# GpSimd makes the rests of the mixing and output weights in two instructions of four blocks each

## The chip, the cores and the metric

The kernel runs on one core of a Trainium2 chip. The metric is the device time of one execution in microseconds (us), the median of a few runs; lower is better. A profile of one further execution goes with it, with the start, the length and the releaser of each instruction. TensorE is PE there (its weight loads PEld), VectorE DVE, ScalarE ACT, GpSimd POOL and the queue that issues the loads SP.

## The reference, cut to what matters

One inference step of a decoder layer for 512 prompt tokens and 8 sample tokens, taken together as 520 columns, with 1024 channels:

    x <- LN1(alpha*x + 0.5*SwiGLU_1(x))
    z  = x @ w_in -> [C | B | h | p | g_a | g_p]
    y_a = B * conv3_causal(C * h)
    y_p = scale * blockdiag_linear(mean_trailing_w(p) - p)     windows 2/4/8/16, one per group
    m   = sigmoid(g_a) * y_a + sigmoid(g_p) * y_p
    x <- LN2(alpha*x + m @ w_out)
    x <- LN3(alpha*x + 0.5*SwiGLU_2(x))

All of it is fp32, and the matrix products are wanted to nearly that accuracy.

## The kernel before

**Products.** Every operand of a product is kept in two parts: the value rounded to the fast matmul type (the high part, `wh` or `xh`) and the rest, value minus high part (`wl` or `xl`). A product is then three matmuls for each 128x128 block and each half of the 520 columns: high times high, high times low, low times high (lines 1293 to 1295, or 1310 to 1313 for both halves at once).

**A weight's way.** A chunk of a weight is eight blocks of 128x128, that is 128 partitions by 1024 numbers (the second factor of a feed-forward layer comes in chunks of 12 or 10 blocks, the pooling weight in chunks of 2). SP loads it into `raw`, ScalarE rounds it into `wh` (`round_chunk`, its copies are all of line 605) and counts `hi_ready`, GpSimd subtracts (`split`, line 550) into `wl` and counts `lo_ready`, and TensorE waits until `lo_ready` has reached the chunk's number `lo_no` before it begins the product. The numbers are made when the program is written: `split_next` counts one for each chunk, in GpSimd's order. There are seven chunk places in `wh`, `wl` and `raw`, so weights are prepared up to about six chunks ahead; a place is free again when `w_used` has reached the number of the product that used it.

**Stages in order.** Feed-forward 1 (its weights are prepared in halves of four blocks by `split_pair`, line 559: three instructions for a pair, one behind the other), the second factor "down", LN1, the mixing of four groups with 48 chunks ("mix", 0 to 47), the output product with 8 chunks ("out"), LN2, feed-forward 2, LN3. The first four mixing chunks are prepared during the end of down (areas `mixed_hi`, `mixed_lo`, `mixed_raw`), the others from the end of LN1 on, and the last output chunk in an area of its own (`last_*`). GpSimd also makes the low part of x after each LayerNorm (`x_lo`, line 576).

**VectorE in the mixing.** For each group VectorE makes the pooled difference `q32` from the p product (lines 1193 to 1211: copies, window sums at line 1203, corrections at 1206 to 1211) and its low part `ql` (line 1216); TensorE's pooling product waits for it. Then, for each of two channel tiles, it makes u = C*h (lines 1224 to 1227), keeps its tail (1229, 1230), runs the three taps of the convolution over the prompt and the samples (line 1237 for the first tap, 1239 for the others) and multiplies by B (line 1243, out of PSUM), which counts `ya_made` and so frees a pair of PSUM banks; the next use of that pair is the product of chunk 6 in the first group. The sums by g_a and g_p follow (1246 to 1253), and the low part of m (line 1256, `m_ready`).

**Around LN2 and LN1.** Behind the last low part of m, VectorE scales x by alpha (line 1076), adds the first output tile (1085) and casts it (1087, `turn`); TensorE's shift sums (line 1397) wait for that cast. Near the end of down it adds tiles to x (line 1112) and sums them and their squares (lines 1101 and 1105; the squares are ScalarE's, lines 657 to 664).

Of the kernel before, what the change touches and what calls it, by code (L numbers as in the profile page):

```python
# [30 lines left out]
ALU = mybir.AluOpType  # L31
ACT = mybir.ActivationFunctionType
AX_X = mybir.AxisListType.X
F32 = mybir.dt.float32
# [21 lines left out]
def build(nc, x_prompt, x_sample, state_conv, state_pool, ln1_g, ln1_b, ffn1_wg, ffn1_wu, ffn1_wd,  # L56
# [12 lines left out]
    K = D // P  # L69
    HK = K // 2  # L70
# [7 lines left out]
    HELD = (12, KF - 12)  # L78
# [14 lines left out]
    with ExitStack() as ctx:  # L93
# [3 lines left out]
        def sem(name):  # L97
            return ctx.enter_context(nc.semaphore(name))
# [97 lines left out]
        def pair_tiles(ap, kk, h):  # L196

            return ap[:, 2 * kk:2 * kk + 2, h * H:(h + 1) * H]
# [24 lines left out]
        lo_ready = sem("lo_ready")  # L223
# [85 lines left out]
        for n in range(2):  # L309
# [18 lines left out]
            if n == 0:  # L328
                for c in range(12 * G):
                    counted("mix", c)  # L330
                for d in range(K):
# [7 lines left out]
        RING, FIRST, MIXED, SECOND, LAST = ((wh, wl, raw), (first_hi, first_lo, first_raw), (mixed_hi, mixed_lo, mixed_raw),  # L339
                                            (second_hi, second_lo, second_raw), (last_hi, last_lo, last_raw))  # L340
        area, slot, lands, free, landed, hi_no, lo_no = {}, {}, {}, {}, {}, {}, {}
        free_from = [0] * SLOTS
        landings = [0] * (SLOTS + 5)
        halves = [0, 0]
# [12 lines left out]

        def split_next(what):
            halves[0] += 1
            halves[1] += 1  # L360
            hi_no[what], lo_no[what] = halves

        def chunk_place(what, at, size):
            place(what, at, size, what)
            split_next(what)

        def open_place(what, j, where, free_after):
            area[what], slot[what] = where, 2 * j
            free[what] = free_after
            landing(what, SLOTS + (4 if where is LAST else j))  # L370
            split_next(what)
# [13 lines left out]
        for n in range(2):  # L385
# [10 lines left out]
            if n == 0:  # L396
# [2 lines left out]
                for d in range(K - 1):  # L399
                    chunk_place(("out", d), 2 * ((12 * G + d + 4) % 7), 2)  # L400
                open_place(("out", K - 1), 0, LAST, number[0, "down", 1, K - 1])

        def size_of(what):
            if what[0] == "mix" and what[1] % 12 == 4:
                return 2
            return HELD[what[2]] if what[1] == "down" else K

        def held(part, what):
            return area[what][part][:, slot[what] * HK:slot[what] * HK + size_of(what), :]

        HI, LO, RAW = 0, 1, 2
# [13 lines left out]
        def pair_no(n, f):  # L425
            return (KF - 2) * n + f - 1
# [108 lines left out]
        @block.gpsimd  # L535
        def _(pool):
            made = Signal(const_ready)
            made.on(nc.gpsimd.memset(ident[:], 0.0))
            pool.wait_ge(const_ready, 1)
            made.on(nc.gpsimd.affine_select(out=ident[:], in_=ident[:], compare_op=ALU.not_equal, fill=1.0,  # L540
                                            base=0, pattern=[[-1, P]], channel_multiplier=1))
            made.on(nc.gpsimd.memset(ones_mean[:], 1.0 / D))
            assert made.n == 3
            for i in range(max(POOL_WINDOWS) - 1):
                made.on(nc.gpsimd.memset(rcount[:, i:i + 1], 1.0 / (i + 1)))

            def split(what):

                pool.wait_ge(hi_ready, hi_no[what])
                nc.gpsimd.tensor_tensor(held(LO, what), held(RAW, what), held(HI, what).bitcast(F32),  # L550
                                        ALU.subtract).then_inc(lo_ready, 1)

            def split_pair(n, f):
                pool.wait_ge(hi_ready, hi_no[n, f])

                pool.wait_ge(t4_made, pair_no(n, f))
                for name in ("B11", "B21", "B22"):
                    s = slot[n, name, f]
                    nc.gpsimd.tensor_tensor(wl_slot[:, s, :], raw_slot[:, s, :], wh_slot[:, s, :].bitcast(F32),  # L559
                                            ALU.subtract).then_inc(lo_ready, 1)  # L560

            def split_ffn(n, f_first):
                for g, (f0, f1) in enumerate(SPANS):
                    for f in range(f0 if g else f_first, f1):
                        split_pair(n, f)
                    for d in range(K):
                        split((n, "down", g, d))
                        if (n, g) == (0, 1) and d in (3, 4, 5):
                            for j in {3: (0, 1), 4: (2,), 5: (3,)}[d]:
                                split(("mix", j))  # L570

            def x_lo(n, h):

                for kk in range(K // 2):
                    pool.wait_ge(norm[n].round, 4 * h + kk + 1)
                    nc.gpsimd.tensor_tensor(pair_tiles(xl, kk, h), pair_tiles(x32, kk, h),
                                            pair_tiles(xh, kk, h).bitcast(F32), ALU.subtract).then_inc(norm[n].ready, 1)

            for j in range(4):
                split((0, "open", j))  # L580
            split_ffn(0, 2)
            for h in range(2):
                x_lo(0, h)

            nc.gpsimd.memset(pext[:, 0:16], 0.0).then_inc(pads_made, 1)
            nc.gpsimd.memset(uext[:, 0:2], 0.0).then_inc(pads_made, 1)
            for c in range(4, 12 * G):
                split(("mix", c))
            for d in range(K):
                split(("out", d))  # L590
            for j in range(4):
                split((1, "open", j))
            split_pair(1, 2)
            for h in range(2):
                x_lo(1, h)
            split_ffn(1, 3)

            pool.wait_ge(norm[2].offset, 2)
            for kk in range(1, K // 2):
                nc.gpsimd.tensor_tensor(pair_tiles(x32, kk, 1), pair_tiles(x32, kk, 1), offset_twice,  # L600
                                        ALU.subtract).then_inc(pool_minus, 1)
# [1131 lines left out]
```

## Time and profile before

| what | value |
|---|---|
| median of 3 runs | 1096.61 us (1094.86 to 1097.17) |
| the profiled execution, its own time | 1095.99 us |
| its span, first to last instruction | 1094.2 us |
| busy: PE / DVE / POOL / ACT | 1059.0 / 709.8 / 510.5 / 437.1 us |
| share of the chain that ended last: PE / DVE / issue / POOL | 82% / 11% / 3% / 1% |

The span lies 1.8 us under the execution's own time. The chain that ended last is followed back from the last instruction to what released each step; a share of it is time that would shorten the run if it were taken out, until another wait ends later. An engine that is busy less than the span may still be on that chain in some stretch, so the waits are read stretch by stretch.

### The profile page before, as it was taken

How to read it: one execution, taken by the hardware profiler on the slowest of the kernel's cores; microseconds unless marked ns; L12 is line 12 of the kernel's file. 1: busy time of each engine (PE TensorE's matmuls, PEld its weight loads, DVE VectorE, ACT ScalarE, POOL GpSimd, SP SyncE). 2: the span in 40 equal slices, each digit the busy share in tenths (PEclk: the TensorE clock that was granted, in tenths of full speed). 3: DMA queues.
4: the chain of work that ended last, by engine and by line, in shares of the span. 5: the costliest groups of instructions: out<-in, count | busy, mean ns of one | idle time of the engine just before them, and what ended most of it. 6: DMA issues, size and time to landing. Idle time of an engine off the chain costs nothing.

```text
span 1094.2 us, 20812 instructions
## 1 busy us (share of the span) xinstructions
PE 1059.0 (97%) x8731; PEld 1050.6 (96%) x8731; DVE 709.8 (65%) x1019; ACT 437.1 (40%) x658; POOL 510.5 (47%) x259
## 2 busy tenths in 40 slices
PE   8999999999999987999999999989999999999996
PEld 7999999999999987999999999988999999999996
DVE  6999921288847866353636437989996116887476
ACT  4555532155553442232231323455554223555224
POOL 4355554154566345444453445334655433566321
PEclk9999999999999998999999999999999999999999
DMA  9133234233355042232332425103334323333402
GB/s 254 36 101 113 73 106 116 77 101 113 97 136 135 18 104 58 83 100 80 97 101 79 115 82 154 40 1 97 97 97 135 88 68 97 114 100 87 120 26 78
DMA packets 195001, 103.29 MB, mean 94 GB/s; under 512 B 4420, under 2 KB 193428, under 8 KB 194901
## 3 DMA queue, kind: packets, MB, share of 16 engines
q1 hardware_dynamic: 194827, 101.85, 32.7%
q8 instruction: 69, 1.13, 0.4%
q10 hardware_dynamic: 82, 0.12, 0.1%
q14 instruction: 23, 0.19, 0.1%
HBM read 99.74 MB, written 2.48 MB: 93 GB/s over the span
## 4 chain that ended last, share of the span: by engine, by line
PE 82%; DVE 11%; issue 3%; ACT 2%; DMA 1%; POOL 1%; SPq 0%; DVEq 0%; ACTq 0%; POOLq 0%
PE ps L1293 13%; PE ps L1295 13%; PE ps L1294 13%; PE ps L1313 13%; PE ps L1310 13%; PE ps L1311 13%; DVE x L1169 1%; DVE xl L915 1%; DVE x L1150 1%; DVE form_lo L966 1%; DMA mixed_raw<-in_w_in_dram 1%; DMA raw<-in_ffn_wd_dram 1%; ACT wh L605 1%; PE ps L1416 1%; PE ps L1356 1%
## 5 line engine op out<-in xcount | busy, mean ns | idle before, releaser
L550 POOL TENSOR_TENSOR wl<-raw,wh 128x1024 fp32r<-128x1024 f32 (+3 forms) x83 | 225.3, 2721 | 237.5 <-ACT wh L605 237.4
L559 POOL TENSOR_TENSOR wl<-raw,wh 128x512 fp32r<-128x512 f32 x120 | 221.7, 1875 | 227.9 <-DVE raw L941 182.6
L605 ACT ACTIVATE wh<-raw 128x1024 fp32r<-128x1024 f32 (+3 forms) x203 | 238.4, 1179 | 193.2 <-DMA raw<-in_ffn_wd_dram 102.8
L1293 PE MATMUL ps<-form_hi,wh 128*128 128x260 f32 x640 | 181.7, 284 | 3.5 <-ACT temps L605 3.5
L1295 PE MATMUL ps<-form_hi,wl 128*128 128x260 f32 x640 | 181.0, 283 | 0.0
L1294 PE MATMUL ps<-form_lo,wh 128*128 128x260 f32 x640 | 180.9, 283 | 0.0
L1310 PE MATMUL ps<-xh,wh 128*128 128x260 f32 x640 | 168.2, 284 | 5.7 <-DVE ymix L1243 5.7
L1311 PE MATMUL ps<-xl,wh 128*128 128x260 f32 x640 | 167.5, 283 | 0.0
L1310 PE MATMUL ps<-hid_hi,wh 128*128 128x260 f32 x544 | 141.9, 282 | 0.0
L1311 PE MATMUL ps<-hid_lo,wh 128*128 128x260 f32 x544 | 141.8, 282 | 0.0
L1293 PE MATMUL ps<-xh,wh 128*128 128x260 f32 x480 | 136.9, 285 | 2.8 <-DVE temps L973 1.5
L1294 PE MATMUL ps<-xl,wh 128*128 128x260 f32 x480 | 136.0, 283 | 0.0
L1295 PE MATMUL ps<-xh,wl 128*128 128x260 f32 x480 | 135.5, 282 | 0.0
L1313 PE MATMUL ps<-xh,wl 128*128 128x260 f32 x640 | 129.5, 284 | 0.0
L1310 PEld LDWEIGHTS ps<-xh,wh 128*128 128x128 f32 x640 | 121.8, 190 | 6.0 <-DVE ymix L1243 6.0
L1293 PEld LDWEIGHTS ps<-form_hi,wh 128*128 128x128 f32 x640 | 120.4, 188 | 4.6 <-issue 3.3
L1311 PEld LDWEIGHTS ps<-xl,wh 128*128 128x128 f32 x640 | 121.3, 190 | 0.0
L1295 PEld LDWEIGHTS ps<-form_hi,wl 128*128 128x128 f32 x640 | 120.6, 188 | 0.0
L1294 PEld LDWEIGHTS ps<-form_lo,wh 128*128 128x128 f32 x640 | 120.5, 188 | 0.0
L1313 PE MATMUL ps<-hid_hi,wl 128*128 128x260 f32 x544 | 109.5, 283 | 0.0
L1310 PEld LDWEIGHTS ps<-hid_hi,wh 128*128 128x128 f32 x544 | 102.5, 188 | 0.0
L1311 PEld LDWEIGHTS ps<-hid_lo,wh 128*128 128x128 f32 x544 | 102.4, 188 | 0.0
(221 smaller groups left out, 2214.4 us busy)
## 6 DMA issues: line engine op xcount, KB each, us to landing
raw<-in_ffn_wg_dram SPq DMA_DIRECT2D x80, 256.0 KB, 3.3
raw<-in_w_in_dram SPq DMA_DIRECT2D x40, 512.0 KB, 3.9
raw<-in_ffn_wd_dram SPq DMA_DIRECT2D x16, 768.0 KB, 5.9
b<-in_ffn_wu_dram SPq DMA_DIRECT2D x40, 256.0 KB, 3.4
raw<-in_ffn_wu_dram SPq DMA_DIRECT2D x40, 256.0 KB, 3.0
raw<-in_ffn_wd_dram SPq DMA_DIRECT2D x16, 640.0 KB, 5.4
raw<-in_w_out_dram SPq DMA_DIRECT2D x7, 512.0 KB, 3.9
xrow<-in_x_prompt_dram SPq DMA_DIRECT2D x4, 512.0 KB, 5.4
```

The lines of the kernel that those rows point to most:

```text
L550: nc.gpsimd.tensor_tensor(held(LO, what), held(RAW, what), held(HI, what).bitcast(F32), ALU.subtract).then_inc(lo_ready, 1)
L559: nc.gpsimd.tensor_tensor(wl_slot[:, s, :], raw_slot[:, s, :], wh_slot[:, s, :].bitcast(F32), ALU.subtract).then_inc(lo_ready, 1)
L605: return nc.scalar.activation(out, in_, ACT.Copy)
L915: tt(xl[:, k, :], x32[:, k, :], xh[:, k, :].bitcast(F32), ALU.subtract).then_inc(x_ready, 1)
L966: tt(form_lo[:, i, :], form32[:, i, :], form_hi[:, i, :].bitcast(F32), ALU.subtract).then_inc(form_ready, 1)
L1150: tt(pair_tiles(x32, kk, h), pair_tiles(x32, kk, h), offset_twice, ALU.subtract).then_inc(s.minus, 1)
L1293: mm(out, hi, vh, start=start and n == 1, stop=False, skip_group_check=more)
L1294: mm(out, hi, vl, start=False, stop=False, skip_group_check=more)
L1295: ins = mm(out, lo, vh, start=False, stop=n == count, skip_group_check=more)
L1310: mm(bank(pair, h), hi, half(vh, h), start=start and n == 1, stop=False)
L1311: mm(bank(pair, h), hi, half(vl, h), start=False, stop=False)
L1313: ins = mm(bank(pair, h), lo, half(vh, h), start=False, stop=stop and n == count)
```

## The change

`split` on GpSimd gives two instructions of four blocks (128x512) instead of one of eight (128x1024) for every chunk of "mix" and "out" that has eight blocks: 44 mixing chunks and 8 output chunks. The four pooling chunks of two blocks and the chunks of the feed-forward layers stay as they are. Both instructions count `lo_ready`, and `split_next` counts two for such a chunk, so a product still waits for the second one. `size_of` moves ahead of its first use.

```
         def split_next(what):
             halves[0] += 1
-            halves[1] += 1
+            halves[1] += 2 if in_halves(what) else 1
             hi_no[what], lo_no[what] = halves
+
+        def in_halves(what):
+            return what[0] in ("mix", "out") and size_of(what) == K
...
                 pool.wait_ge(hi_ready, hi_no[what])
-                nc.gpsimd.tensor_tensor(held(LO, what), held(RAW, what), held(HI, what).bitcast(F32),
-                                        ALU.subtract).then_inc(lo_ready, 1)
+                lo, raw_, hi = held(LO, what), held(RAW, what), held(HI, what).bitcast(F32)
+                if in_halves(what):
+                    nc.gpsimd.tensor_tensor(lo[:, 0:HK, :], raw_[:, 0:HK, :], hi[:, 0:HK, :],
+                                            ALU.subtract).then_inc(lo_ready, 1)
+                    nc.gpsimd.tensor_tensor(lo[:, HK:K, :], raw_[:, HK:K, :], hi[:, HK:K, :],
+                                            ALU.subtract).then_inc(lo_ready, 1)
+                    return
+                nc.gpsimd.tensor_tensor(lo, raw_, hi, ALU.subtract).then_inc(lo_ready, 1)
```

## Rows read from the trace of the kernel before

**Rows 1.** TensorE's timeline: start, us, instruction, idle before it and its releaser.

```profile
358.82 0.36 PE L1293 MATMUL ps<-hid_hi,wh 128*128 128x260 f32 x1 [0.99 <-POOL wl L550]
...
409.79 0.36 PE L1293 MATMUL ps<-qh,wh 128*128 128x260 f32 x1 [3.14 <-DVE ql L1216]
424.49 0.59 PE L1310 MATMUL ps<-xh,wh 128*128 128x260 f32 x1 [5.75 <-DVE ymix L1243]
...
665.27 0.51 PE L1397 MATMUL ps<-xh,ones_tile 128*128 128x260 f32 x2 [1.56 <-DVE xh L1087]
```

**Rows 2.** Busy time by stretch: length, then PE, PEld, DVE, ACT, POOL, PEclk, DMA.

```profile
450.00:550.00 100.00, 100.00 (x836) 100.00 (x836) 46.83 (x83) 26.59 (x35) 44.53 (x19) 1.00 0.31 88
```

**Rows 3.** VectorE's timeline in the first mixing group.

```profile
402.76 2.20 DVE L1203 TENSOR_TENSOR win<-pext 128x527 f32<-128x527 f32 x1
...
410.66 2.15 DVE L1229 COPY utail<-uext 128x2 f32<-128x2 f32 x1
...
417.75 2.81 DVE L1239 SCALAR_TENSOR_TENSOR ymix<-uext,par,ymix 128x512 f32<-128x512 f32 x1
420.48 2.30 DVE L1239 SCALAR_TENSOR_TENSOR ymix<-usmp,par,ymix 128x8 f32<-128x8 f32 x1
422.81 0.75 DVE L1239 SCALAR_TENSOR_TENSOR ymix<-uext,par,ymix 128x512 f32<-128x512 f32 x1
...
423.74 0.69 DVE L1243 TENSOR_TENSOR ymix<-ymix,ps 128x520 f32<-128x520 f32 x1
```

**Rows 4.** GpSimd's timeline in the same group.

```profile
402.00 2.40 POOL L550 TENSOR_TENSOR wl<-raw,wh 128x1024 fp32r<-128x1024 f32 x1 [0.20 <-ACT wh L605]
404.35 2.85 POOL L550 TENSOR_TENSOR wl<-raw,wh 128x1024 fp32r<-128x1024 f32 x1
...
410.40 9.61 POOL L550 TENSOR_TENSOR wl<-raw,wh 128x1024 fp32r<-128x1024 f32 x4 [3.20 <-ACT wh L605]
420.40 2.35 POOL L550 TENSOR_TENSOR wl<-raw,wh 128x1024 fp32r<-128x1024 f32 x1 [0.40 <-ACT wh L605]
```

**Rows 5.** GpSimd's four-block instructions in the feed-forward stages, one VectorE row beside them.

```profile
L559 POOL TENSOR_TENSOR wl<-raw,wh x120: 1284/2270/2352, 36.3 to 1001.3; 128x512 fp32r<-128x512 f32 x120
...
688.42 1.31 POOL L559 TENSOR_TENSOR wl<-raw,wh 128x512 fp32r<-128x512 f32 x1 [1.43 <-DVE raw L941]
...
689.67 2.93 POOL L559 TENSOR_TENSOR wl<-raw,wh 128x512 fp32r<-128x512 f32 x2
...
747.94 4.36 POOL L559 TENSOR_TENSOR wl<-raw,wh 128x512 fp32r<-128x512 f32 x2 [16.07 <-DVE raw L941]
...
748.92 2.22 DVE L950 TENSOR_TENSOR wl<-raw,wh 128x1024 fp32r<-128x1024 f32 x1
```

**Rows 6.** Busy time by stretch behind three of TensorE's waits (columns as in rows 2).

```profile
411.00:412.00 1.00, 1.00 (x7) 1.00 (x6) 1.00 (x1) 1.00 (x2) 1.00 (x1) 0.50 0.00 0
...
425.50:426.50 1.00, 1.00 (x7) 1.00 (x6) 0.00 (x0) 0.00 (x0) 0.00 (x0) 0.50 0.00 0
...
427.00:428.00 1.00, 1.00 (x9) 1.00 (x8) 0.00 (x0) 0.00 (x0) 0.00 (x0) 0.82 0.00 0
...
666.20:667.20 1.00, 1.00 (x11) 1.00 (x10) 1.00 (x3) 0.65 (x2) 0.00 (x0) 1.00 1.21 289
```

**Rows 7.** Timelines of VectorE and GpSimd behind the last mixing chunk.

```profile
657.74 2.04 DVE L1256 TENSOR_TENSOR ml<-ymix,mh 128x520 fp32r<-128x520 f32 x1 [0.78 <-ACT mh L605]
659.71 3.00 DVE L1076 TENSOR_SCALAR x<-x 128x520 f32<-128x520 f32 x2
...
663.47 1.75 DVE L1087 CAST xh<-x 128x520 fp32r<-128x520 f32 x1
...
656.32 2.90 POOL L550 TENSOR_TENSOR wl<-raw,wh 128x1024 fp32r<-128x1024 f32 x1 [3.37 <-ACT wh L605]
```

**Rows 8.** VectorE's timeline at the end of down.

```profile
347.53 2.18 DVE L1101 TENSOR_TENSOR temps<-temps,x 128x520 f32<-128x520 f32 x1
349.64 3.43 DVE L1105 TENSOR_TENSOR temps<-temps 128x520 f32<-128x520 f32 x1
```

More of the change, by code:

```diff
@@ L341, in build, with size_of @@
         area, slot, lands, free, landed, hi_no, lo_no = {}, {}, {}, {}, {}, {}, {}
+        def size_of(what):
+            if what[0] == "mix" and what[1] % 12 == 4:
+                return 2
+            return HELD[what[2]] if what[1] == "down" else K
         free_from = [0] * SLOTS
@@ L401, in build @@
                 open_place(("out", K - 1), 0, LAST, number[0, "down", 1, K - 1])
[L403 to L406, printed above, removed]
         def held(part, what):
```

## The prediction

> **What bounds the kernel now.** I read the busy times by stretch first: in the middle of the mixing TensorE has no gap at all, while GpSimd is busy less than half of the time [rows 2]; the next 100 us look the same. There neither a shorter nor a longer split changes anything, since each chunk is prepared some six products ahead. So I read TensorE's own timeline for its gaps between the end of down and LN2. Four matter here [rows 1]: 0.99 us at 358.82 for the rest of the last down chunk (GpSimd), 3.14 us at 409.79 for `ql`, 5.75 us at 424.49 for the product y_a of line 1243, and 1.56 us at 665.27 for the cast of line 1087. Three of the four name VectorE, and VectorE is short of time there for a reason that its own timeline shows. The copy of 128x2 at line 1229 took 2.15 us, the tap of 128x8 at line 1239 took 2.30 [rows 3], while the last 512-wide tap, with GpSimd idle beside it, took 0.75.
>
> Lay GpSimd's timeline beside it [rows 4]. From 410.40 on four splits run one behind the other (9.61 us, so 2.40 each), and a fifth from 420.40 to 422.75. The copy of line 1229, begun at 410.66, ends at 412.81, where the first split ends. The 512-wide tap begun at 417.75 ends at 420.56, 0.55 us behind the fourth split's end at 420.01. The 128x8 tap begun at 420.48 ends at 422.78, with the fifth. So a VectorE instruction with two SBUF inputs, or such a copy or scaling, that begins during a GpSimd subtract stands until that subtract is over; then it runs (0.55 us for 512 columns with two inputs, about 0.25 with one, 0.04 for a tiny one), and the next subtract stands behind it: the one at 404.35 took 2.85 instead of 2.40, because the window sum of line 1203 ran first, to 404.96. Strictly in turn: one VectorE instruction for each GpSimd instruction. Five VectorE instructions in a row pay a whole split each between 410.66 and 422.78. An operand in PSUM frees an instruction of it: line 1243 is 0.69.
>
> **What the change does, step by step.** It adds 52 GpSimd instructions. A four-block subtract has rows in the feed-forward stages [rows 5]: 1.31 us alone (1284 ns at least), and 689.67 - 688.42 = 1.25 from one start to the next. I take 1.25. The bounds are half of 2.40, 1.20, and 1.31. Two halves are thus 2.5 instead of 2.4, 0.1 us dearer for each chunk, 5 us more of GpSimd in all; its idle time hides that (44.53 busy of 100 in rows 2), save in the three places below.
>
> The Trainium skill says, in "Perfetto Trace Analysis", section "GPSIMD Engine Instruction", that a GpSimd span isn't to be trusted and that one should time by the spacing of starts. Here span and spacing differ by 0.06 us, so with the span the step at 424 below would lose 7 x 0.06 = 0.4 us of its gain; the trace doesn't settle which is right.
>
> *The wait for ql, 409.79.* Chunks 5 and 6 are split from 402.00 to 407.20 [rows 4]. Four halves take 4 x 1.25 = 5.0 us, and four VectorE instructions with two SBUF inputs now pass, one behind each (1203, 1206, 1207, 1209): 2 x 0.55 + 2 x 0.04 = 1.2. That ends at 402.00 + 6.2 = 408.2. Before, only 1203 and 1206 were held, and 1207 and 1209 followed the second split freely: 407.20 + 0.75 + 0.04 = 408.0. VectorE is let in sooner, but held more often: 0.2 us lost, bounds 0 and 0.5. The pooling product moves by so much, which the next wait absorbs. I count nothing.
>
> *The wait for y_a, 424.49.* Seven VectorE instructions lie between 410.66 and line 1243: the copy 1229, two of line 1237 and four of line 1239 (1230 slips in). Before, the first five paid a split each. After, each of the seven pays a half: 7 x 1.25 = 8.75 us from 410.40, and their own time between is 2 x 0.55 + 0.25 + 4 x 0.04 = 1.5. So the last tap ends at 420.65; line 1243 with its 0.06 gap takes 0.75: 421.4 instead of 424.43, **3.0 us** sooner. The chunks for it are there (chunks 7 to 10, whose splits ran from 410.40 to 420.01 without a gap, are eight halves). TensorE ends chunk 5 at 418.74 as before, so it still waits, 2.7 instead of 5.75 us: all 3.0 reach it. With 1.20 for a half 3.4, with 1.31 2.6.
>
> *Clock.* Behind the waits of 3.14 and 5.75 us the granted clock was 0.50, behind that of 1.56 it was 1.00 [rows 6]; that is 1.2 and 2.4 GHz. From 424.49 it stays at half until a little behind 427.0, where a stretch of 1 us has a mean of 0.82 (0.36 of it at half): 2.87 us, which cost 1.4. The new wait of 2.7 is nearer to 3.14 than to 1.56, so I leave the 1.4 where it is; at full clock it is a further gain and belongs to the range.
>
> *The wait for the cast, 665.27.* The split of 656.32 took 2.90 because line 1253 ran first; its own 2.40 began at 656.82 [rows 7]. Its first half ends at 658.07, `ml` (line 1256) runs to 658.62 instead of 659.78, the second half to 659.9. Of the two scalings of line 1076 one passes at once (660.15), the other behind the first half of the split that comes at 660.01 (661.65). Line 1085 (PSUM) ends at 662.4, the cast stands behind the second half and ends at 663.15, where it ended at 665.22. TensorE is there at 663.7, so its wait vanishes: **1.6 us**. If the cast meets one more half, it ends at 664.4, and 0.9 of it is left.
>
> *The wait for the last down chunk, 358.82.* Line 1101 stood behind the split of the fourth mixing chunk (2.18 us instead of 0.7, to 349.71), and line 1105 behind the ten-block split that followed, to 353.07 [rows 8]. Line 1112, the square and the rounding of the last down chunk come after it, and then that chunk's split, which is what TensorE waits for. With halves line 1101 passes 1.2 us sooner, at 348.5, and line 1105 stands behind the second half only: 348.5 + 1.25 + 0.55 = 350.3, in front of the ten-block split, which isn't cut and now waits for it. The rounding comes up to 2.8 us sooner; of the split behind it more than the 0.99 that TensorE lacks. **1.0 us**, all of the wait; the bound below is 0, if the last chunk's load lands too late for that.
>
> Sum: 1.0 + 0 + 3.0 + 1.6 = 5.6. Behind 424 TensorE has no gap up to 654, and what comes after LN2 is paced by TensorE's products, so no later wait takes it back; the loads follow `w_used`, so they move with it. From the profiled execution's 1095.99 that gives 1090.4. The median of the runs lies 0.6 above that execution, so I predict 1091.0.
>
> **Rivals.** (A) The forecast: turns are taken between the halves too. For it: two four-block subtracts with no wait between them took 4.36 from 747.94 on instead of 2.5, and VectorE's 1024-wide subtract, begun at 748.92, ended at 751.14, inside that stretch [rows 5]: it got in between them. Chance 0.62.
>
> (B) Only the y_a stall shrinks. At 358 and 665 ScalarE's rounding and the loads decide (the split of 656.32 waits for ScalarE), and a VectorE instruction that comes earlier only meets the next split. Gain 2.2 to 3.4, 1093.5. Against it: in both places the chain, followed back, runs through instructions that stand behind a split [rows 7, 8]. Chance 0.18.
>
> (C) No seam: the two halves hold VectorE out as one. Then the five instructions still pay a whole split each, 0.1 dearer, and the time is 1096.6 + 0.5 = 1097.1, within 0.2%. Against it are the rows just named. The Trainium skill, "GPSIMD Engine Reference", section "Instruction dispatch", says that each of GpSimd's cores begins the next instruction as soon as it has finished its own share, with no barrier between; by that rule a seam might never show, and (C) would be the outcome; the VectorE instruction that got in at 748.92 speaks against it. Chance 0.13.
>
> (D) Slower. A half doesn't cost 1.25 but the median of its 120 rows, 2.27 [rows 5], and VectorE pays that each time: 4 x 1.02 = 4.1 more in the ql step, which moves the second stretch, and 7 x 1.02 = 7.1 more there, together 11.2 against the 5.6 of gain: 5.6 slower, 1102.2. It decides from 1.25 + (5.6 + 2.2) / 11 = 1.96 us a half on. Against it: the median contains VectorE's own turns (1024 wide, 1.1 us each); the two from 689.67 on took 2.93 with two 260-wide turns in them. Chance 0.07.
>
> **Numbers.** Runs of this kernel that differ by under 0.2% (2.2 us) can't be told apart. Faster 0.62 + 0.18 = 0.80, same 0.13, slower 0.07. The range holds (A) with its bounds, down to 1091.0 - 1.4 (clock) - 0.4 (half at 1.20) - 0.6 (the profiled execution to the median) = 1088.6, and (B) up to 1096.6 - 2.2 = 1094.4; (A) alone is 1088.6 to 1092.6, a loss of 0.4 at 424, 0.7 at 665 and 0.5 at `ql` taken together.
>
> **What will show it.** On VectorE's timeline of the first group the held instructions should end 1.3 us apart, not 2.4, and line 1243 should end near 421.4 less what was won at 358. On TensorE's the waits should be about 0, 3, 2.7 and 0. `ql` earlier than now, or a wait at 665 as before, would show a wrong turn order; line 1239 at 2.3 and more would be (C). I am wrong above all if another wait behind LN2 takes the 1.6 back, or if the clock falls in a stretch where it is full now.

## The result, and the profile after

The changed kernel takes 1088.11 us (median of 4 runs, 1087.43 to 1088.78) against 1096.22 us before: ratio 0.9925, 95% interval 0.9913 to 0.9937, so 8.2 us faster (6.9 to 9.5). The direction and the mechanism were as forecast; the gain was larger than the 5.6 us of the sum, and the time lies 0.5 us below the range.

TensorE's timeline of the changed kernel (line numbers are 10 higher than before; the halves of a split are lines 556 and 558, a split left whole is line 561):

```profile
222.27 0.39 PE L1303 MATMUL ps<-form_hi,wh 128*128 128x260 f32 x1 [0.20 <-ACT temps L615]
...
406.92 0.36 PE L1303 MATMUL ps<-qh,wh 128*128 128x260 f32 x1 [3.06 <-DVE ql L1226]
418.17 0.39 PE L1320 MATMUL ps<-xh,wh 128*128 128x260 f32 x1 [3.84 <-DVE ymix L1253]
687.07 1.11 PE L1416 MATMUL ps<-ones_mean,temps 128*65 128x1 f32 x16 [0.58 <-DVE temps L1111]
```

Of the four gaps of [rows 1] two are gone (0.99 for the last down chunk, 1.56 at the cast), the one for `ql` is 3.06 instead of 3.14, and the one for y_a 3.84 instead of 5.75. VectorE's timeline of the first group, to be read against [rows 3]:

```profile
407.79 1.06 DVE L1239 COPY utail<-uext 128x2 f32<-128x2 f32 x1
...
410.29 1.27 DVE L1247 TENSOR_SCALAR ymix<-usmp,par 128x8 f32<-128x8 f32 x1
411.60 1.73 DVE L1249 SCALAR_TENSOR_TENSOR ymix<-uext,par,ymix 128x512 f32<-128x512 f32 x1
413.25 1.25 DVE L1249 SCALAR_TENSOR_TENSOR ymix<-usmp,par,ymix 128x8 f32<-128x8 f32 x1
414.53 1.72 DVE L1249 SCALAR_TENSOR_TENSOR ymix<-uext,par,ymix 128x512 f32<-128x512 f32 x1
416.17 1.22 DVE L1249 SCALAR_TENSOR_TENSOR ymix<-usmp,par,ymix 128x8 f32<-128x8 f32 x1
417.42 0.70 DVE L1253 TENSOR_TENSOR ymix<-ymix,ps 128x520 f32<-128x520 f32 x1
```

GpSimd's, against [rows 4]:

```profile
407.53 1.30 POOL L556 TENSOR_TENSOR wl<-raw,wh 128x512 fp32r<-128x512 f32 x1 [2.41 <-ACT wh L615]
408.79 1.29 POOL L558 TENSOR_TENSOR wl<-raw,wh 128x512 fp32r<-128x512 f32 x1
410.04 1.49 POOL L556 TENSOR_TENSOR wl<-raw,wh 128x512 fp32r<-128x512 f32 x1
411.48 1.29 POOL L558 TENSOR_TENSOR wl<-raw,wh 128x512 fp32r<-128x512 f32 x1
412.73 1.74 POOL L556 TENSOR_TENSOR wl<-raw,wh 128x512 fp32r<-128x512 f32 x1
...
415.66 1.71 POOL L556 TENSOR_TENSOR wl<-raw,wh 128x512 fp32r<-128x512 f32 x1
417.33 1.26 POOL L558 TENSOR_TENSOR wl<-raw,wh 128x512 fp32r<-128x512 f32 x1
```

The reader sees the turns: each VectorE instruction ends just behind a half (413.25 + 1.25 = 414.50 behind 412.73 + 1.74 = 414.47), and a half that follows a 512-wide tap takes 1.7 instead of 1.3, because it stood behind that tap. Seven halves now hold seven instructions (five splits held five before). Before, the tiny tap of line 1239 paid 2.30; now it pays 1.25. From 407.53 to 408.79, on to 410.04, and from 411.48 to 412.73 the halves start 1.25 to 1.26 apart, with no more than a copy or a tiny tap between them (with VectorE idle beside them, at 23 places of this profile, four-block subtracts start 1.24 to 1.26 apart). So a half costs 1.25. The seventh half ends at 415.66 + 1.71 = 417.37, 9.84 us from 407.53; less 7 x 1.25 that leaves 1.1 us of VectorE's own.

VectorE's timeline at the two ends, against [rows 8] and [rows 7]:

```profile
346.25 1.08 DVE L1111 TENSOR_TENSOR temps<-temps,x 128x520 f32<-128x520 f32 x1
347.25 1.79 DVE L1115 TENSOR_TENSOR temps<-temps 128x520 f32<-128x520 f32 x1
...
651.70 0.94 DVE L1266 TENSOR_TENSOR ml<-ymix,mh 128x520 fp32r<-128x520 f32 x1 [0.78 <-ACT mh L615]
652.56 2.96 DVE L1086 TENSOR_SCALAR x<-x 128x520 f32<-128x520 f32 x2
...
656.29 0.67 DVE L1097 CAST xh<-x 128x520 fp32r<-128x520 f32 x1
```

The sum at the end of down took 1.79 instead of 3.43, `ml` 0.94 instead of 2.04, the cast 0.67 instead of 1.75.

**By stretches.** From TensorE's timeline above and [rows 1], and the two rows of before that answer to the first and the last line of that timeline (the first of these times, the start of the second half of feed-forward 1, is called the mark below):

```profile
223.85 0.39 PE L1293 MATMUL ps<-form_hi,wh 128*128 128x260 f32 x1 [0.20 <-ACT temps L605]
...
695.35 1.10 PE L1406 MATMUL ps<-ones_mean,temps 128*65 128x1 f32 x16 [0.60 <-DVE temps L1101]
```

| stretch | before | changed | gain |
|---|---|---|---|
| start to the second half of feed-forward 1 | 223.85 | 222.27 | 1.58 |
| from there to the pooling product (end of the ql wait) | 185.94 | 184.65 | 1.29 |
| from there to the end of the y_a wait | 14.70 | 11.25 | 3.45 |
| from there to the statistics of LN2 | 270.86 | 268.90 | 1.96 |
| from there to the end of the span | 398.85 | 398.53 | 0.32 |

The three middle rows hold what the change touches: 6.7 of 8.6 us. The first row lies ahead of the first cut split.

### The profile page after: what moved, and what is told of

Its sections match the earlier page's. It is cut to its first block, busy times and chain, and to the rows that moved or that the text cites. A ratio compares the mean times of both kernels' runs of the same rounds, so it can differ in the third digit from the quotient of the medians.

```text
span 1085.6 us, 20864 instructions
## 1 busy us (share of the span) xinstructions
PE 1054.4 (97%) x8731; PEld 1047.7 (97%) x8731; DVE 688.7 (63%) x1019; ACT 437.2 (40%) x658; POOL 525.6 (48%) x311
## 4 chain that ended last, share of the span: by engine, by line
PE 85%; DVE 10%; issue 2%; ACT 2%; DMA 1%; POOL 0%; SPq 0%; ACTq 0%; DVEq 0%; POOLq 0%
PE ps L1303 14%; PE ps L1323 14%; PE ps L1320 14%; PE ps L1321 14%; PE ps L1305 14%; PE ps L1304 14%; DVE x L1179 1%; DVE xl L925 1%; DVE x L1160 1%; DVE form_lo L976 1%; DMA raw<-in_ffn_wd_dram 1%; DMA xrow<-in_x_prompt_dram 1%; PE ps L1426 1%; PE ps L1366 1%; PE ps L1416 0%
## 5 line engine op out<-in xcount | busy, mean ns | idle before, releaser
L569 POOL TENSOR_TENSOR wl<-raw,wh 128x512 fp32r<-128x512 f32 x120 | 221.6, 1874 | 226.2 <-DVE raw L951 182.3
L561 POOL TENSOR_TENSOR wl<-raw,wh 128x1536 fp32r<-128x1536 f32 (+2 forms) x36 | 108.1, 3010 | 107.1 <-ACT wh L615 107.1
L556 POOL TENSOR_TENSOR wl<-raw,wh 128x512 fp32r<-128x512 f32 x47 | 67.0, 1426 | 110.8 <-ACT wh L615 110.8
```

The lines of the kernel that those rows point to most:

```text
L556: nc.gpsimd.tensor_tensor(lo[:, 0:HK, :], raw_[:, 0:HK, :], hi[:, 0:HK, :], ALU.subtract).then_inc(lo_ready, 1)
L561: nc.gpsimd.tensor_tensor(lo, raw_, hi, ALU.subtract).then_inc(lo_ready, 1)
```

## The experiments

All are timed against the kernel before on the same chip, which there had medians of 1095.0 (35 runs, 1090.35 to 1099.66, for `e1` to `e4`), 1096.94 (10 runs, `e5` to `e8`) and 1095.22 (16 runs, `e9` to `e12`).

**The parts.** Three kernels cut only some of the splits, and the kernel before ran once more beside them.

```
 def in_halves(what):        # e1
-    return what[0] in ("mix", "out") and size_of(what) == K
+    return what[0] == "mix" and 5 <= what[1] <= 11
 def in_halves(what):        # e2
+    return (what[0] == "mix" and what[1] < 4) or (what[0] == "out" and what[1] >= 5)
 def in_halves(what):        # e3
+    return (what[0] == "mix" and what[1] >= 12 and size_of(what) == K) or (what[0] == "out" and what[1] < 5)
```

> Halves only for the mixing chunks 5 to 11 (prepared while VectorE makes the first y_a); all others whole. Theory (turns between GpSimd and VectorE, three places): the wait for y_a shrinks as in the changed kernel, 3.4 us of gain, 1092.8; the waits at the end of down (1.0) and at the cast behind the last output of the mixing (1.6) stay. Rival (the gain comes from all 52 cut splits, spread over the mixing): 7 of 52 cut, about 1 us, 1095. Rival (no step of the wait, only another start of the program): 0 or all of it, without a change of the wait.

Measured: 1091.88 us, ratio 0.9964 (0.9949 to 0.9978), 3.9 us faster. Its waits:

```profile
408.70 0.36 PE L1303 MATMUL ps<-qh,wh 128*128 128x260 f32 x1 [3.06 <-DVE ql L1226]
419.95 0.39 PE L1320 MATMUL ps<-xh,wh 128*128 128x260 f32 x1 [2.32 <-DVE ymix L1253]
...
659.45 0.51 PE L1407 MATMUL ps<-xh,ones_tile 128*128 128x260 f32 x2 [1.54 <-DVE xh L1097]
```

From 408.70 to 419.95 it takes 11.25 us, as the changed kernel does; the wait at the cast stays.

> Halves only for the first four mixing chunks (prepared at the end of down) and the last three output chunks (prepared when the mixing ends). Theory: the wait of 0.99 for the last down chunk and the two in front of the shift sums (0.17 and 1.56) vanish, the wait for y_a stays at 5.7; with the refill behind each wait 1.2 + 2.2 = 3.4 us of gain, 1092.8; by idle alone 2.7, 1093.5. Rival (spread over all splits): 7 of 52, about 1 us.

Measured: 1092.65 us, 0.9972 (0.9958 to 0.9986), 3.1 us faster. The wait for y_a is 5.79; the other three are gone.

> Halves only for the mixing chunks 12 to 47 and the output chunks 0 to 4, where TensorE has no gap. Theory: no change, 1096.2 within 1 us, although 38 of the 52 instructions are added and the mean of a VectorE instruction in the mixing falls. Rival (spread over all splits): 38 of 52 of the 8 us, so 6 us of gain, 1090.

Measured: 1096.01 us, 0.9999 (0.9980 to 1.0018): no difference, with 38 of the 52 added instructions. Its waits are those of before (0.95, 3.16, 5.76, 0.17, 1.53). So the gain is made in the three places and, within some 2 us, nowhere else; the parts give 3.9 + 3.1 + 0.1 = 7.1 us, within the interval of the whole.

> The kernel before, unchanged, as a measure of what two programs that are the same differ by, and of how far TensorE's first product of the second half of feed-forward 1 (at 223.85 in the profile of before, at 222.27 in that of the changed kernel, both far ahead of the first cut split) moves by itself. Theory (its 1.6 us are chance): a start between 222 and 224.5, no difference in the median. Rival (the changed program starts sooner for good): 223.8 again, and the times of the changed kernel keep the 1.6.

Measured: 1095.48 us, 1.0008 (0.9992 to 1.0024), a mark at 223.28. But two things differ from the profile that the prediction was read from. There is no wait at the cast, because both scalings of line 1076 began before the next split (660.94):

```profile
660.47 0.76 DVE L1076 TENSOR_SCALAR x<-x 128x520 f32<-128x520 f32 x2
...
662.45 1.34 DVE L1087 CAST xh<-x 128x520 fp32r<-128x520 f32 x1
```

In the profile of before the second scaling came in that split's turn, and the pair took 3.00 [rows 7]. And TensorE ran at half clock behind the y_a wait from 423.9 to 429.8, twice as long as before.

**The whole again, and GpSimd held back instead.** `e5` is the changed kernel. `e6` leaves every split whole and lets GpSimd wait until y_a is made; `e7` does so in the changed kernel; `e8` cuts into four.

```
             for c in range(4, 12 * G):          # e6, e7
+                if c == 6:
+                    pool.wait_ge(ya_made, 1)
                 split(("mix", c))
...
+                    for k in range(0, K, 2):     # e8, four for lo_ready
+                        nc.gpsimd.tensor_tensor(lo[:, k:k + 2, :], raw_[:, k:k + 2, :], hi[:, k:k + 2, :],
+                                                ALU.subtract).then_inc(lo_ready, 1)
```

> The changed kernel, unchanged, beside many runs of the kernel before on one chip. Theory (three places, as the first group and the two ends gave alone: 3.9 and 3.1 us): 7.0 us of gain, ratio 0.9936, and a start of the second half of feed-forward 1 anywhere between 221.5 and 224. Rival (the first pair of medians, four runs each): 8.1 us, 0.9925, by something the parts don't hold.

Measured: 1087.44 us, 0.9924 (0.9902 to 0.9947), mark at 221.99. The three middle stretches are 184.77, 11.26 and 268.86, those of the first profile within 0.13 us. The interval reaches from 5.8 to 10.7 us of gain and so excludes neither the 7.0 nor the 8.1.

> Whole splits everywhere, as before, but GpSimd waits for the first y_a before it splits chunk 6, so that no split runs beside VectorE's taps. Theory (turns): the taps run free, 2.6 us instead of 13, ql comes about 1.8 us sooner (one held instruction instead of two), y_a stands ahead of TensorE's end of chunk 5, and the wait of 5.75 vanishes with its half clock: 7 to 9 us of gain from the first group alone, 1087 to 1089, with the waits at 358 and 665 as before. Rival (VectorE is slow in the first group for another reason, such as its waits on semaphores or PSUM): the taps stay at 2 us and more each, and chunk 6 comes late: slower by 2 to 4 us.

Measured: 1084.43 us, 0.9893 (0.9872 to 0.9913), 11.7 us faster. VectorE's and GpSimd's timelines, with GpSimd's wait:

```profile
407.75 0.17 DVE L1231 COPY utail<-uext 128x2 f32<-128x2 f32 x1
...
409.23 0.22 DVE L1241 SCALAR_TENSOR_TENSOR ymix<-usmp,par,ymix 128x8 f32<-128x8 f32 x1
...
410.41 0.70 DVE L1245 TENSOR_TENSOR ymix<-ymix,ps 128x520 f32<-128x520 f32 x1
...
411.18 15.54 POOL L550 TENSOR_TENSOR wl<-raw,wh 128x1024 fp32r<-128x1024 f32 x6 [7.84 <-DVE ymix L1245]
```

The copy of 128x2 takes 0.17 instead of 2.15, and line 1245 (1243 before) ends 3.4 us behind that copy's start instead of 13.8. TensorE no longer waits for y_a. The gain is larger than the 7 to 9 expected. One part I had left out: chunk 5 itself ran at half clock behind the ql wait (0.50 from 411 to 412 in [rows 6]). With y_a early that spell would no longer be hidden, and here it doesn't come (ql wait 1.28); it is worth 1.5 us, since from the end of the ql wait to the end of chunk 5 it took 8.95 us with it in the kernel before (424.49 - 5.75 - 409.79) and 7.41 without it in the changed kernel. Another part of the difference in this profile is that the wait at the cast, expected to stay, is gone: both scalings came before the next split, as in `e4`. What makes up the rest wasn't tested.

> The changed kernel with the same wait of GpSimd for the first y_a. Theory: the gain of the hold and that of the two ends add up, 10 to 12 us, about 1084 to 1086. Rival: the ends and the hold pay the same wait, no more than 9.

Measured: 1079.96 us, 0.9860 (0.9837 to 0.9882), 15.4 us faster: the fastest kernel of the study. The two gains add up (11.7 + 3.1 = 14.8).

> Four splits of two blocks each instead of two of four, for the same chunks. A split of two blocks took 0.75 alone. Theory (one VectorE instruction per GpSimd instruction): seven held instructions pay 0.7 each instead of 1.2, so y_a comes about 3.5 us sooner than with halves, the wait for it falls to about 0, and the total gain to 9 to 11 us; GpSimd is 0.5 us dearer per chunk, hidden. Rival (the fixed price of a GpSimd instruction eats it): no better than halves.

Measured: 1084.31 us, 0.9899 (0.9875 to 0.9923), 11.1 us faster. The tiny taps pay 0.70 each, and the wait for y_a is gone. A new wait of 0.64 for GpSimd stands at another down chunk (353.25); that the dearer splits cause it wasn't tested.

**The clock by itself.** Transposes of the identity into a free bank keep TensorE at work in the wait; they are extra work and change no result.

```
                 wproduct(5, 2)
+                if g == 0:
+                    pe.wait_ge(yp_copied, 2)
+                    for _ in range(34):          # 26 in the changed kernel
+                        nc.tensor.transpose(ps[:, 2, 0:P], ident[:], ident[:])
```

> The kernel before with 34 transposes of the identity into a free PSUM bank behind chunk 5, so that TensorE works through most of its wait for the first y_a (they add work that the reference doesn't need, and change no result). Theory (part of the gain was the clock: behind the long wait TensorE ran at half clock for one or two spells of 3.4 us, each costing 1.7): the wait stays, y_a comes no sooner, but the granted clock is 1.00 behind it, 1.7 to 3.4 us of gain. Rival (the clock behind the wait doesn't matter, or falls anyway): no gain.

Measured: 1092.16 us, 0.9977 (0.9963 to 0.9992), 2.5 us faster (0.7 to 4.1), although y_a comes no sooner (14.72 us behind the end of the ql wait, 14.70 before). TensorE's timeline at the end of the wait:

```profile
423.67 0.39 PE L1310 MATMUL ps<-xh,wh 128*128 128x260 f32 x1 [2.07 <-DVE ymix L1243]
```

The busy time of the stretch behind it, columns as in [rows 2], with the clock at 1.00 where the kernel before has 0.50 [rows 6] (`e9` has no wait at the cast either; from y_a to LN2's statistics it took 267.77 us, `e4` and `e11`, also without that wait, 270.44 and 270.48):

```profile
424.00:425.00 1.00, 1.00 (x11) 1.00 (x10) 0.35 (x1) 0.00 (x0) 0.00 (x0) 1.00 0.06 16
```

> The changed kernel with 26 such transposes at the same place. Theory: its one spell at half clock behind y_a goes, 1.7 us of gain on the changed kernel, 0.9908 of the kernel before; rival: no gain.

Measured: 1087.65 us, 0.9925 (0.9911 to 0.9939), no faster than the changed kernel. In its profile the half clock behind y_a is gone, but a spell came behind the ql wait (408.4 to 411.8), so that chunk 5 ended at 416.7 and the 26 transposes ran past y_a, to 419.75. From the end of the ql wait to LN2's statistics it took 278.87 us against 280.12 in `e5`: 1.25 gained there, not seen in the median. It tells nothing apart.

> The kernel before once more, one look. If the start of the program (TensorE's first transposes, the first product of the second half of feed-forward 1 between 221.6 and 223.9 so far) is chance, it may come at 222 here; if it belongs to the program, at 223 to 224.

Measured: 1095.37 us (one execution), mark at 223.56, again half clock for about 6 us behind y_a and no wait at the cast. Busy time by stretch:

```profile
428.00:429.00 1.00, 1.00 (x6) 1.00 (x6) 0.00 (x0) 0.00 (x0) 0.00 (x0) 0.50 0.00 0
```

In the profile of before, 427 to 428 had 0.82 already [rows 6].

> The changed kernel once more, one look. Chance: a start at 223 to 224 is possible; the program's own: about 222 again.

Measured: 1088.55 us (one execution), mark at 223.05. The same program thus starts at 222 or at 223, by chance; the stretches are 184.61, 11.25 and 268.91.

## Why the prediction was right and wrong, by its own steps

**Turns between the engines: right.** (A) held, at each of the seven instructions. (C), no seam between two halves, is refuted: line 1249's tiny tap paid 1.25, not 2.3. The Trainium skill says in "GPSIMD Engine Reference", section "Instruction dispatch", that GpSimd's cores begin the next instruction without a barrier; the seam showed all the same, with 1.7 instead of 1.3 us for the half behind a wide tap. (B), only the y_a stall, is refuted by `e2` (3.1 us without it). (D) is refuted by the 1.25 us of a half. That an operand in PSUM frees an instruction holds too: the 0.69 of line 1243 in [rows 3] was read with GpSimd idle, but in the changed kernel that line took 0.70 (417.42) beside a half (417.33).

**The wait for ql: right**, nothing gained or lost (3.06 against 3.14).

**The wait for y_a: right, size low.** 3.0 forecast, 3.45 measured (3.44 in `e12` against `e11`). The half was sized rightly, at 1.25. Too large was VectorE's own time between the halves: 1.5 forecast, 1.1 measured, since a half behind a two-input tap grew by 0.42 to 0.45, not 0.55, and the tiny taps added nothing. That 3.45 is also what the bound of 1.20 for a half gave is chance. The Trainium skill ("Perfetto Trace Analysis", section "GPSIMD Engine Instruction") advises to time by the spacing of starts; the trace agrees, with 1.24 to 1.26 by starts against spans of 1.28 to 1.30, as long as VectorE takes no long turn between (1.44 from 410.04 to 411.48 holds one).

The wait itself came out at 3.84, where 2.7 was forecast. TensorE did not end chunk 5 as before: the spell at half clock behind the ql wait (410.3 to 413.7 before) is gone, so it was there 1.5 us sooner and waited longer. That changes no time: in `e1` the spell came, the wait was 2.32, and the stretch is 11.25 all the same.

**The two ends: right in the execution that I read, size low.** 1.0 and 1.6 forecast. The stretch to the pooling product gave 1.29 (0.99 of wait and 0.08 at ql among it), the last one 1.96 in the first pair of profiles. A wait that vanishes seems to give back about 0.2 us more than its idle time: the first product behind one took 0.36 us [rows 1], where products in a row take 0.28 and start 0.12 apart. I have not measured that by itself. The 1.6 hung on a race: in `e4` and `e11`, the same kernel, the wait at the cast isn't there at all, and what the last stretch still gives there (1.6 us) is mostly the clock, by an estimate: 6 us at half clock against 3.4 us are 1.3 us of work.

**The clock: the step that failed.** I left it at zero because the spell at half clock behind y_a would stay, and I took its length from one execution. It does stay, one of about 3.4 us in all three profiles of the changed kernel (half clock from 418.9 to 422.3 in the first, and full clock behind its ql wait; columns as in [rows 2]):

```profile
407.00:411.00 4.00, 4.00 (x34) 4.00 (x35) 3.93 (x7) 4.00 (x6) 3.47 (x3) 1.00 0.27 72
419.00:422.00 3.00, 3.00 (x16) 3.00 (x15) 0.15 (x1) 0.00 (x0) 2.53 (x2) 0.50 0.00 0
```

But the kernel before has about 6 us of it behind y_a in `e4` and `e11` (so have `e2` and `e3`, whose first group is as before), and 2.9 us in the execution that I read. What it costs is shown by `e9`: 2.5 us of the kernel before (0.7 to 4.1; 2.7 by the stretch behind y_a) are clock, since y_a comes no sooner there. The stretch from y_a to LN2 took 270.86 in the profile I had, 270.44 in `e4`, 270.48 in `e11` (6 us at half clock, no wait at the cast) and 272.26 in `e3` (6 us and the wait), always 268.9 in the changed kernel. So this stretch is worth 1.5 to 3.4 us by the execution, where I put a fixed 1.6. In the first pair of profiles taken alone the clock gave nothing: 2.9 us at half clock before, 3.4 after; there what lies beyond the sizes stands in the first row of the stretches, 1.58 us ahead of the first cut split.

The clocks listed for the timed runs say that the execution I read was a good one. Its mean granted clock was 0.993, that of `e4`'s and `e11`'s profiles 0.992; but of the 61 runs of the kernel before in the experiments 38 had 0.990 or less, with a median of 1097.1 us, against 1093.4 for the 19 that had 0.992 or more. The 11 runs of the changed kernel all had 0.992 to 0.995. So the kernel before mostly lost more at half clock than its profiles show, and the changed kernel doesn't; in which stretches, beyond the one behind y_a, no profile of it shows (in `e1`, `e3` and `e6` a spell came behind LN2).

**The range: too narrow.** The sizes alone (6.7 instead of 5.6) would have left the time inside it, at 1089.9. It was made around one execution with 0.6 us for the spread of runs. The kernel before ran between 1090.35 and 1099.66; the clock, the turn at the cast and the start of the program (marks from 221.64 to 223.85 over all profiles) each move it by 1.5 us or more. In the three profiles of the changed kernel only the start still varies, and its runs lie between 1086.38 and 1088.78. The middle stretches of the profiles give 6.1 (`e5` against `e4`), 6.7 (the first pair) and 6.7 us (`e12` against `e11`), up to 8.0 with the shape of `e3`; the medians give 8.2 and 8.3 with intervals that reach down to 6.9 and 5.8. How much of the last 1 to 1.5 us is the clock of the kernel before and how much the start stays open: the marks of the kernel before (223.28 to 223.85) lie above those of the changed one (221.99 to 223.05) by 1.1 us in the mean of three, but kernels with cut splits also stood at 223.63 (`e2`) and 223.37 (`e10`).

## What to carry to other kernels

Beside a GpSimd subtract that reads two operands from SBUF, the length of that one instruction was the price of one VectorE instruction with both inputs in SBUF, and of one copy or scaling within SBUF, even of 2 or 8 columns; line 1243, with an operand in PSUM, went free. Look for VectorE instructions that take as long as a GpSimd one, cut GpSimd's or, better, hold it back while a chain of short VectorE instructions has TensorE waiting (8.2 us with the cut here, 11.7 with the hold, 15.4 with both). Only the places where TensorE waits count: 38 of the 52 cuts changed nothing. Before predicting within a few us, read more than one profile of the kernel, because a race of 0.2 us between the two engines or one spell at half clock was worth some 1.5 us, and compare the clock of the profiled execution with those of the timed runs.

## What the runs showed of the hardware that was not expected

A wait of TensorE costs more than its length, and not always the same. Behind a wait of 2.07 (`e9`, with the transposes ahead of it) or 2.32 us (`e1`) the granted clock stayed at 1.00; behind 2.49 (`e8`) it fell to 0.50; behind 3.06 it fell in `e1` and `e10`, and stayed in the three profiles of the changed kernel, where it then fell behind the next wait of 3.84 to 3.86; behind 5.75 it fell for 2.9 or about 6 us. A spell of 3.4 us cost some 1.5 us (8.95 us with it, 7.41 without, from the end of the ql wait to the end of chunk 5). Spells also came behind LN2, between 702 and 719, in `e1`, `e3` and `e6` and in no other profile; there the time from LN2's statistics to the end was 400.0 to 400.8 us instead of 398.3 to 399.0.

Two VectorE instructions can pass in one turn if the second begins before GpSimd does: the copy of line 1230 in the first group of every profile, and both scalings in `e4`.
